# Sparse attention with the values as the stationary operand for two heads of a group, and probabilities scaled before they are transposed

## The chip, the cores and the metric

The kernel runs on 1 core of one Trainium2 chip. The metric is the device time of one execution in microseconds (us). Before the change it was 1943.29 us, the median of 3 runs (1943.13 to 1945.08).

## The reference, cut to what matters

Two transformer blocks on 512 tokens of 1024 channels, all in float32. The change lies in the sparse attention (NSA) of the second block: 16 query heads of 64 channels in 4 groups, each group with its own keys and values, and three branches whose results are gated and summed.

```python
p_cmp = masked_softmax(einsum('bghtd,bngd->bghtn', qg, k_cmp), cmp_end[None, :] <= t[:, None])
o_cmp = einsum('bghtn,bngd->btghd', p_cmp, v_cmp)            # 31 compressed blocks
p_sel = masked_softmax(einsum('bghtd,bgtkd->bghtk', qg, k_g), pos <= t)
o_sel = einsum('bghtk,bgtkd->btghd', p_sel, v_g)             # selected blocks
p_win = masked_softmax(einsum('bghtd,bkgd->bghtk', qg, k_w), wmask)
o_win = einsum('bghtk,bkgd->btghd', p_win, v_w)              # window of 512
o = g[..., 0:1] * o_cmp + g[..., 1:2] * o_sel + g[..., 2:3] * o_win
return o.reshape(B, QB, G * Hg * dk) @ w_out
```

With 512 tokens all 8 blocks of 64 keys are selected and the window covers everything, so the selected and the window branch are both plain causal attention, with keys and values of their own.

## The kernel before, in words

Everything is written out by hand for five engines with semaphores; each engine does its instructions in the order of the program. Token tiles are 128 rows (`t` = 0 to 3). Float32 precision is kept by splitting an operand into a high part (rounded to fp32r) and a low part (the rest), so that most products are two or three matmuls.

The stage of the change has two halves. In the first, the projections are made and the compressed branch runs: for each `t` TensorE makes block scores, VectorE softens them (`soften`), ScalarE takes the exponential (`block_exp`), TensorE transposes (`block_turn`) and multiplies by the compressed values (`block_values`), and VectorE (`finish`, L2290) divides, gates and writes the result into `ot`, tokens on the partitions. Keys go to `hT`/`hL` (high and low), in between (`key_low`), values to `nv` with the high part in columns 0 to 63 and the low part in 64 to 127.

The second half is `pair_attention_stage` (L825). A *unit* is one head, one query tile `t`, one of the two branches, with 128·(t+1) keys; a *pair* is the two branches of the same head and tile. There are 64 pairs, in the order head outermost and `t` = 0, 1, 2, 3 inside. Each pair goes through these steps, and the engines take a pair at step `s` as follows:

- TensorE: `turn(s-1)` (transposes of the probabilities, L864), `values(s-2)` (L877, L878: the transposed probabilities are stationary, `nv` moves), `scores(s+1)` (L853, six matmuls);
- VectorE: maximum of the scores of pair `s` (L922), low parts of the transposed probabilities of pair `s-1` (L929), then for pair `s-3` the reciprocal (L934), the gate (L936) and the scaling of the result (L940);
- ScalarE: high parts of pair `s-1` (L900), exponentials of pair `s` with their sums (L909);
- GpSimd adds the branches and the two halves of the value columns into `ot` (L962 to L964).

TensorE's `turn` of a unit waits until the low part of the unit two before it is made, since both use one PSUM bank (`pe.wait_ge(low, v_ - 1)`).

After that stage all engines meet, and `turn_split_stage` transposes `ot` (32 transposes, L685), with ScalarE and VectorE splitting it into `hT` and `hL`; the product with `nsa_w_out_2` (`token_stage`) reads those.

Of the kernel before, what the change touches and what calls it, by code (L numbers as in the profile page):

```python
# [27 lines left out]
P = 128  # L28
# [131 lines left out]
def build(nc, w, out):  # L160

    ctx = ExitStack()
    with ctx:
# [326 lines left out]
        def token_stage(block, name, actT, kt, chunks, evac, engines, tiles=NT, norm_gain=None, norm_dst=None,  # L490
                        banks=((0, 1, 2, 3), (4, 5, 6, 7)), ready=no_wait, vacant=no_wait, before_last=None,
                        norm_bufs=(None, None)):
# [8 lines left out]
            with ExitStack() as sc:  # L501
# [6 lines left out]
                def _(pe):  # L508
                    for c, (n0, per, width, wname) in enumerate(slots):
# [8 lines left out]
                        def products(s, kk, wh, wl, t):  # L518
# [6 lines left out]
                            return product(bank[banks[c % 2][t]][:, 0:width], (actT[0][:, k, tok_], actT[1][:, k, tok_]),  # L525
# [298 lines left out]

        def pair_attention_stage(block, name, pairs, scratch, keys_ready, blocks_ready):  # L825

            prob, probT, probL, put = scratch
            nprob, nT, nL, nput = (t.shape[1] for t in scratch)
            n = len(pairs)
            with ExitStack() as sc:
                scored, peaked, exped, turned, high, low, summed, divided, collected, chain, chain_g = (
                    sem(f"{name}_{s}", sc)
                    for s in ("scored", "peaked", "exped", "turned", "high", "low", "summed", "divided", "collected",
                              "chain", "chain_g"))
                npeak = [stat[:, 20 + 2 * i:22 + 2 * i] for i in range(2)]  # L840
                total = [stat[:, 24 + 2 * i:26 + 2 * i] for i in range(4)]
                by = [stat[:, 32 + 2 * i:34 + 2 * i] for i in range(2)]

                @block.tensor
                def _(pe):
                    def scores(p):
                        keys_ready(pe, p)
                        if p >= 2:
                            pe.wait_ge(exped, 2 * p - 2)
                        for b, unit in enumerate(pairs[p]["units"]):  # L850
                            sc_ = unit["scores"]
                            for j, (c0, cn, lhsT, rhs) in enumerate(sc_):
                                mm = nc.tensor.matmul(bank[2 * (p % 2) + b][:, c0:c0 + cn], lhsT=lhsT, rhs=rhs,  # L853
                                                      start=(j == 0), stop=(j == len(sc_) - 1))
                        mm.then_inc(scored, 1)

                    def turn(p):
                        for b, unit in enumerate(pairs[p]["units"]):
                            v_ = 2 * p + b
                            pe.wait_ge(exped, v_ + 1)  # L860
                            if p >= 1:
                                pe.wait_ge(low, v_ - 1)
                            for j, (c0, _) in enumerate(unit["keys"]):
                                mm = nc.tensor.transpose(bank[4 + b][:, j * P:(j + 1) * P],  # L864
                                                         prob[:, v_ % nprob, c0:c0 + P], ident)
                            mm.then_inc(turned, 1)

                    def values(p):
                        if p >= 2:
                            pe.wait_ge(divided, p - 1)  # L870
                        for b, unit in enumerate(pairs[p]["units"]):
                            v_ = 2 * p + b
                            pe.wait_ge(low, v_ + 1)
                            to, keys = bank[6 + p % 2][:, b * P:(b + 1) * P], unit["keys"]
                            for j, (_, val) in enumerate(keys):
                                cut = slice(j * P, (j + 1) * P)
                                nc.tensor.matmul(to, lhsT=probT[:, v_ % nT, cut], rhs=val, start=(j == 0), stop=False)  # L877
                                mm = nc.tensor.matmul(to[:, 0:HD], lhsT=probL[:, v_ % nL, cut], rhs=val[:, 0:HD],  # L878
                                                      start=False, stop=(j == len(keys) - 1))
                            mm.then_inc(summed, 1)  # L880

                    scores(0)
                    blocks_ready(pe)
                    for s in range(n + 2):
                        if 1 <= s <= n:
                            turn(s - 1)
                        if s >= 2:
                            values(s - 2)
                        if s + 1 < n:
                            scores(s + 1)  # L890

                @block.scalar
                def _(a):
                    for s in range(n + 1):
                        for v_ in ((2 * s - 2, 2 * s - 1) if s >= 1 else ()):
                            a.wait_ge(turned, v_ + 1)
                            if v_ >= nT:
                                a.wait_ge(summed, v_ - nT + 1)
                            k = len(pairs[v_ // 2]["units"][v_ % 2]["keys"]) * P
                            nc.scalar.activation(probT[:, v_ % nT, 0:k], bank[4 + v_ % 2][:, 0:k], ACT.Copy).then_inc(high, 1)  # L900
                        for b in range(2 if s < n else 0):
                            v_, wd = 2 * s + b, pairs[s]["units"][b]["width"]
                            if b == 0:
                                a.wait_ge(peaked, s + 1)
# [1352 lines left out]
        def _(v):  # L2257
# [82 lines left out]
            for t in range(NT):  # L2340
                values_out(0, t)
# [187 lines left out]
```

## Time and profile before

| | |
|---|---|
| median of 3 runs | 1943.29 us |
| profiled execution: its own time | 1944.18 us |
| profiled execution: span of the trace | 1942.2 us |
| mean granted TensorE clock | 0.977 |
| busy, TensorE matmul | 1865.9 us (96%) |
| busy, TensorE weight load | 1552.2 us (80%) |
| busy, VectorE | 681.9 us (35%) |
| busy, ScalarE | 705.7 us (36%) |
| busy, GpSimd | 771.7 us (40%) |

The span is what the trace covers; the execution's own time has 2 us more around it. Engines are named PE (TensorE matmul), PEld (its weight loads), DVE (VectorE), ACT (ScalarE), POOL (GpSimd), SP (the queue that issues DMAs). The recorded durations of matmuls overlap, since they are pipelined; how fast they follow each other is read from the starts of consecutive rows. The attention stage of the change lies at 1141 to 1320 us of the span.

### The profile page before, as it was taken

The numbers are of one execution on the slowest core, as the hardware profiler recorded it, in microseconds if no ns is written. First come the engines' busy times: TensorE is split into PE (matmuls) and PEld (weight loads), VectorE is DVE, ScalarE is ACT, GpSimd is POOL, SyncE is SP. The second block draws the span as 40 slices with busy tenths as digits, with TensorE's granted clock in tenths as the row PEclk, the third lists the DMA queues.
The fourth block names the chain that finished last, engine by engine and source line by source line (L and its number), as shares of the span: only waits on it lengthen the run. The fifth ranks groups of instructions, "written<-read, shape, count | busy, mean of one in ns | idle before, by whom it ended". The sixth has DMA issues, their size and how long they took to land. (4 is left out here: it accounts for less than half of the span.)

```text
span 1942.2 us, 24139 instructions
## 1 busy us (share of the span) xinstructions
PE 1865.9 (96%) x9390; PEld 1552.2 (80%) x9390; DVE 681.9 (35%) x1240; ACT 705.7 (36%) x1355; POOL 771.7 (40%) x530
## 2 busy tenths in 40 slices
PE   6999999999999999999899989999999999999998
PEld 4988776778877888888688879997887778888886
DVE  2443334341532110110355368884302343303322
ACT  3233434232333221232444246764433333313322
POOL 2443322324444444444346224443461234444542
PEclk8999999999999999999999889999999999999999
DMA  6222121113343323332334130002341222333331
GB/s 215 87 77 65 45 60 42 47 55 95 109 152 87 98 92 93 98 98 98 87 102 134 44 87 2 1 2 88 101 148 55 65 76 87 97 99 98 97 105 48
DMA packets 222880, 161.92 MB, mean 83 GB/s; under 512 B 9768, under 2 KB 197296, under 8 KB 222768
## 3 DMA queue, kind: packets, MB, share of 16 engines
q1 hardware_dynamic: 221712, 159.32, 27.1%
q8 instruction: 75, 1.23, 0.3%
q10 hardware_dynamic: 1056, 1.06, 0.2%
q14 instruction: 37, 0.30, 0.0%
HBM read 156.15 MB, written 2.11 MB: 81 GB/s over the span
## 5 line engine op out<-in xcount | busy, mean ns | idle before, releaser
L300 POOL TENSOR_TENSOR w_low<-ring,w_high 128x1024 fp32r<-128x1024 f32 (+2 forms) x303 | 681.5, 2254 | 932.2 <-ACT w_high L292 932.2
L313 PE MATMUL psum<-hT,w_high 128*128 128x512 f32 x1232 | 492.1, 399 | 10.1 <-PEq L177 6.4
L314 PE MATMUL psum<-hL,w_high 128*128 128x512 f32 x1232 | 485.2, 394 | 0.0
L315 PE MATMUL psum<-hT,w_low 128*128 128x512 f32 x1232 | 484.9, 394 | 0.0
L292 ACT ACTIVATE w_high<-ring 128x1024 fp32r<-128x1024 f32 (+2 forms) x303 | 296.8, 981 | 511.2 <-PE psum L315 511.2
L313 PEld LDWEIGHTS psum<-hT,w_high 128*128 128x128 f32 x1232 | 234.9, 191 | 63.7 <-issue 11.7
L315 PEld LDWEIGHTS psum<-hT,w_low 128*128 128x128 f32 x1232 | 234.5, 190 | 50.2
L314 PEld LDWEIGHTS psum<-hL,w_high 128*128 128x128 f32 x1232 | 235.0, 191 | 47.4
L313 PE MATMUL psum<-w_high,ffn_act 128*128 128x512 f32 x352 | 139.1, 395 | 0.0
L315 PE MATMUL psum<-w_high,ffn_act 128*128 128x512 f32 x352 | 138.9, 395 | 0.0
L314 PE MATMUL psum<-w_low,ffn_act 128*128 128x512 f32 x352 | 138.9, 395 | 0.0
L313 PE MATMUL psum<-w_high,hT 128*128 128x512 f32 (+2 forms) x384 | 132.1, 344 | 3.6 <-POOL w_low L300 3.0
L990 DVE TENSOR_TENSOR x<-x,psum 128x512 f32<-128x512 f32 x56 | 36.0, 683 | 271.2 <-PE psum L315 271.2
L314 PE MATMUL psum<-w_low,hT 128*128 128x512 f32 (+2 forms) x384 | 130.6, 340 | 0.0
L315 PE MATMUL psum<-w_high,hL 128*128 128x512 f32 (+2 forms) x384 | 130.6, 340 | 0.0
L1940 DVE TENSOR_TENSOR ffn_ac<-ffn_sl,psum 128x512 f32<-128x512 f32 x44 | 30.3, 688 | 277.0 <-PE psum L315 277.0
L313 PEld LDWEIGHTS psum<-w_high,hT 128*128 128x128 f32 x384 | 73.4, 191 | 12.7 <-POOL w_low L300 4.2
L315 PEld LDWEIGHTS psum<-w_high,hL 128*128 128x128 f32 x384 | 73.3, 191 | 7.8
L314 PEld LDWEIGHTS psum<-w_low,hT 128*128 128x128 f32 x384 | 73.5, 191 | 7.5
L314 PEld LDWEIGHTS psum<-w_low,ffn_act 128*128 128x128 f32 x352 | 66.3, 188 | 15.5
L315 PEld LDWEIGHTS psum<-w_high,ffn_act 128*128 128x128 f32 x352 | 66.3, 188 | 15.4
L313 PEld LDWEIGHTS psum<-w_high,ffn_act 128*128 128x128 f32 x352 | 66.3, 188 | 15.4
(360 smaller groups left out, 2691.1 us busy)
## 6 DMA issues: line engine op xcount, KB each, us to landing
ring<-in_w_in SPq DMA_DIRECT2D x58, 512.0 KB, 3.6
ring<-in_ffn_w_up SPq DMA_DIRECT2D x44, 512.0 KB, 3.7
ring<-in_w_gate SPq DMA_DIRECT2D x22, 512.0 KB, 3.8
ring<-in_w_up SPq DMA_DIRECT2D x22, 512.0 KB, 3.8
ring<-in_w_down SPq DMA_DIRECT2D x20, 512.0 KB, 3.5
ring<-in_ffn_w_down SPq DMA_DIRECT2D x20, 512.0 KB, 3.6
ring<-in_nsa_w_in SPq DMA_DIRECT2D x18, 512.0 KB, 3.6
ring<-in_ca_wkv SPq DMA_DIRECT2D x16, 512.0 KB, 3.8
```

What stands on the lines that cost most here:

```text
L292: nc.scalar.activation(tile_view(w_high, n, SPLIT), tile_view(ring, n, RING), ACT.Copy).then_inc(w_hi, 1)
L300: nc.gpsimd.tensor_tensor(tile_view(w_low, n, SPLIT), tile_view(ring, n, RING), tile_view(w_high, n, SPLIT), ALU.subtract).then_inc(w_lo, 1)
L313: nc.tensor.matmul(ps, lhsT=sh, rhs=mh, start=first, stop=False)
L314: nc.tensor.matmul(ps, lhsT=sh, rhs=ml_, start=False, stop=False)
L315: return nc.tensor.matmul(ps, lhsT=sl, rhs=mh, start=False, stop=last)
L990: return nc.vector.tensor_tensor(dst, dst, ps, ALU.add)
L1940: nc.vector.tensor_tensor(ac[:, f % 2, :], sl[:, f % 2, :], bank[2 * ((pair0 + f) % 4) + 1][:, :], ALU.mult).then_inc(acted, 1)
```

## The change

The pairs are made otherwise: a pair is now two neighbouring heads of one group, with the same tile and the same branch, so that both units share keys and values. The order is group, `t`, half of the group (`hp`), branch (`b`); two consecutive pairs give one result of two heads. In `values` the value tile `nv` is stationary, and the transposed probabilities of the two heads move together, 256 columns at a time; the result comes out transposed (channels on the partitions), which is what the following product needs. So `ot` becomes `oT`, the 32 transposes of `turn_split_stage` are gone, and the chunks of `oT` are split into `hT`/`hL` inside the stage as they get ready (`chunk_high` on ScalarE, a subtraction on GpSimd, the last two on VectorE after the stage), in places given by `place`.

Since tokens are now columns, division and gate can't follow the product: GpSimd multiplies every unit's probabilities by the reciprocal sum and the gate before `turn` (L2404), and `turn` waits for that. VectorE takes the reciprocal of the pair just exponentiated. The values lag the scores by one pair more. The compressed branch is changed in the same way (`norm_blocks` before `block_turn`, `finish` only copies).

```diff
-            def finish(t):
+            def norm_blocks(t):
+                sv_ = cscores[:, t % 2, :, :]
                 v.wait_ge(c_exped, t + 1)
...
                 link(nc.vector.tensor_tensor(stat[:, 100:116], stat[:, 80:96], gates[:, t, :, 0], ALU.mult))
+                nc.vector.tensor_tensor(sv_, sv_, stat[:, 100:116].unsqueeze(2).to_broadcast([P, NSA_H, 32]),
+                                        ALU.mult).then_inc(c_scaled, 1)
+
+            def finish(t):
                 v.wait_ge(c_summed, t + 1)
                 for b in range(2):
...
+                    ins = nc.vector.tensor_copy(oT[:, 4 * b:4 * b + 4, q_tile(t)],
+                                                bank[4 + b].rearrange("p (c n) -> p c n", n=P))
                 ins.then_inc(c_done, 1)
...
             soften(3)
-            for i in range(2, 8):
+            for i in range(2, 4):
+                key_low(i)
+            norm_blocks(3)
+            for i in range(4, 8):
                 key_low(i)
             finish(2)
             finish(3)
...
+        npairs = [(g, t, hp, b) for g in range(NSA_G) for t in range(NT) for hp in range(2) for b in range(2)]
...
+            def turn(p):
+                t = npairs[p][1]
+                for v_ in (2 * p, 2 * p + 1):
+                    pe.wait_ge(p_scaled, v_ + 1)
+                    if v_ >= 2:
+                        pe.wait_ge(p_low, v_ - 1)
+                    for j in range(t + 1):
+                        mm = nc.tensor.transpose(bank[4 + v_ % 2][:, j * P:(j + 1) * P], nprob[:, v_ % 6, j * P:(j + 1) * P], ident)
+                    mm.then_inc(p_turned, 1)
+
+            def values(p):
...
+                    if not last:
+                        mm = nc.tensor.matmul(to, lhsT=nv[:, j, kb, :], rhs=nprobT[:, at_:at_ + 2, cut], start=first, stop=False)
+                    mm = nc.tensor.matmul(to[0:HD], lhsT=nv[:, j, kb, 0:HD], rhs=nprobL[:, at_:at_ + 2, cut],
+                                          start=False, stop=False)
...
+            for s in range(n_np + 3):
+                if s >= 3:
+                    values(s - 3)
+                if 1 <= s <= n_np:
+                    turn(s - 1)
+                if s + 1 < n_np:
+                    scores(s + 1)
...
+        @block.vector
+        def _(v):
+            link = Chain(v, p_chain)
+            for s in range(n_np + 4):
+                if s < n_np:
+                    wd = (npairs[s][1] + 1) * P
+                    v.wait_ge(p_scored, s + 1)
...
+                    nc.vector.tensor_reduce(np_peak[s % 2], psum[:, 2 * (s % 2):2 * (s % 2) + 2, 0:wd], AXX,
+                                            ALU.max, negate=True).then_inc(p_peaked, 1)
+                for v_ in ((2 * s - 4, 2 * s - 3) if 2 <= s < n_np + 2 else ()):
...
+                    v.wait_ge(p_high, v_ + 1)
...
+                    nc.vector.tensor_tensor(nprobL[:, v_ % 4, 0:(t + 1) * P], bank[4 + v_ % 2][:, 0:(t + 1) * P],
+                                            nprobT[:, v_ % 4, 0:(t + 1) * P], ALU.subtract).then_inc(p_low, 1)
+                if s < n_np:
+                    v.wait_ge(p_exped, 2 * s + 2)
...
+                    nc.vector.reciprocal(np_recip[s % 3], np_total[s % 3]).then_inc(p_inverted, 1)
+                if s >= 4 and s % 2 == 0:
...
+                    v.wait_ge(p_summed, 2 * o + 2)
...
+                    for dst, src in halves:
+                        ins = nc.vector.tensor_tensor(dst, src[0:HD], dst, ALU.add)
+                    link(ins)
+                    for dst, src in halves:
+                        ins = nc.vector.tensor_tensor(dst, src[HD:P], dst, ALU.add)
+                    ins.then_inc(p_added, 1)
...
+        @block.gpsimd
+        def _(g_):
+            for v_ in range(2 * n_np):
...
+                nc.gpsimd.tensor_scalar(nprob[:, v_ % 6, 0:wd], nprob[:, v_ % 6, 0:wd], np_recip[v_ // 2 % 3][:, v_ % 2:v_ % 2 + 1],
+                                        gates[:, t, h, 1 + kb // 4:2 + kb // 4], ALU.mult, ALU.mult).then_inc(p_scaled, 1)
...
-        turned_o = turn_split_stage(block, "oT", [(tok(ot, c * P), (hT[:, c, :], hL[:, c, :])) for c in range(8)])
```

ScalarE's order in the new stage is: at step `s` the high parts of pair `s-2`, then the exponentials of pair `s`, which wait for its maximum.

TensorE in the middle of the stage of before, the step that transposes a pair at `t` = 3 (`const,nprob` are transposes, `nv,nprobT` and `nv,nprobL` the values, `hT,nq`, `hL,nq` and `const_r` the scores with their mask):

```order
L864 MATMUL psum<-const,nprob 128x128 x8
L877 MATMUL psum<-nv,nprobT 128x128
L878 MATMUL psum<-nv,nprobL 128x64
...
L853 MATMUL psum<-hT,nq 128x256
L853 MATMUL psum<-hL,nq 128x256
L853 MATMUL psum<-const_r 128x128
```

The same engine after the change, one step at `t` = 3:

```order
L2306 MATMUL psum<-nprobT,nv 128x256
L2307 MATMUL psum<-nprobL,nv 64x256
...
L2291 MATMUL psum<-const,nprob 128x128 x8
L2279 MATMUL psum<-hT,nq 128x512
L2280 MATMUL psum<-hL,nq 128x512
L2281 MATMUL psum<-const_r 128x128
```

The values now stand ahead of the transposes, are half as many and twice or four times as wide; the transposes stand directly ahead of the next scores.

VectorE, the step of before whose maximum is of a pair at `t` = 3 (maximum, low parts, then three instructions for a pair three back):

```order
L922 TENSOR_REDUCE stat<-psum 128x2
L929 TENSOR_TENSOR nprobL<-psum,nprobT 128x384 x2
L934 RECIPROCAL stat<-stat 128x2
L936 TENSOR_TENSOR stat<-stat,ngate 128x2
L940 TENSOR_TENSOR nput<-psum,stat 128x256
```

And two steps of after (the `oT` rows are there in every second step only):

```order
L2367 TENSOR_REDUCE stat<-psum 128x2
L2374 TENSOR_TENSOR nprobL<-psum,nprobT 128x512 x2
L2380 RECIPROCAL stat<-stat 128x2
L2388 TENSOR_TENSOR oT<-psum,oT 64x128 x2
L2391 TENSOR_TENSOR oT<-psum,oT 64x128 x2
L2367 TENSOR_REDUCE stat<-psum 128x2
```

What moved here does not show in the rows' kinds but in their pairs: the low parts behind a maximum are now those of the pair two before it (before: one before it), and the reciprocal is that of the same pair (before: three before it).

## Rows read from the trace of the kernel before

**Rows 1.** Busy time by engine in two stretches, granted clock, DMA share, GB/s.

```profile
1141.00:1320.00 179.00, 175.22 (x1346) 159.29 (x1344) 147.93 (x386) 123.05 (x384) 69.47 (x190) 0.99 0.03 8
1126.00:1141.00 15.00, 8.60 (x33) 6.82 (x33) 11.82 (x19) 5.97 (x10) 2.34 (x1) 0.68 0.78 193
```

**Rows 2.** PE in order of time: start, duration, line, operands.

```profile
1179.40 0.60 PE L864 MATMUL psum<-const,nprob 128*128 128x128 f32 x4
1179.76 0.31 PE L877 MATMUL psum<-nv,nprobT 128*128 128x128 f32 x1
...
1180.20 0.48 PE L853 MATMUL psum<-hT,nq 128*128 128x512 f32 x1
...
1181.33 0.22 PE L853 MATMUL psum<-const_r 128*128 128x128 f32 x1
```

**Rows 3.** PE in order of time: scores of a pair at t = 0; 256 columns, elsewhere.

```profile
1204.69 0.31 PE L853 MATMUL psum<-hT,nq 128*128 128x128 f32 x1
...
1205.28 0.27 PE L853 MATMUL psum<-const_r 128*128 128x128 f32 x1
...
1078.67 0.28 PE L313 MATMUL psum<-w_high,hT 128*128 128x256 f32 x1
1078.79 0.28 PE L314 MATMUL psum<-w_low,hT 128*128 128x256 f32 x1
```

**Rows 4.** Groups by line and shape, 1141 to 1320: busy, mean ns, idle before.

```profile
L877 PE MATMUL psum<-nv,nprobT 128*128 128x128 f32 x320 | 77.4, 308 | 0.9 <-DVE nput L940 0.9
L962 POOL TENSOR_TENSOR nput<-nput 128x128 f32<-128x128 f32 x64 | 29.3, 458 | 104.5 <-DVE nput L940 104.4
L929 DVE TENSOR_TENSOR nprobL<-psum,nprobT 128x512 fp32r<-128x512 f32 x32 | 22.1, 692 | 3.6 <-ACT nprobT L900 3.4
L964 POOL TENSOR_TENSOR ot<-ot,nput 128x64 f32<-128x64 f32 x63 | 20.3, 322 | 4.9
L922 DVE TENSOR_REDUCE stat<-psum 128x2 f32<-128x1024 f32 x16 | 19.4, 1215 | 1.4 <-PE psum L853 1.4
L929 DVE TENSOR_TENSOR nprobL<-psum,nprobT 128x128 fp32r<-128x128 f32 x32 | 9.2, 287 | 7.3 <-PE psum L878 7.0 <-ACT nprobT L900 0.2
L922 DVE TENSOR_REDUCE stat<-psum 128x2 f32<-128x256 f32 x16 | 6.6, 416 | 0.3 <-DVE ot L2300 0.3
```

**Rows 5.** DVE in order of time: the maximum and the low parts behind it.

```profile
1160.24 1.21 DVE L922 TENSOR_REDUCE stat<-psum 128x2 f32<-128x1024 f32 x1
1161.37 1.01 DVE L929 TENSOR_TENSOR nprobL<-psum,nprobT 128x384 fp32r<-128x384 f32 x2
```

**Rows 6.** ACT in order of time: two exponentials at t = 0, then at t = 3.

```profile
1143.74 0.37 ACT L909 ACTIVATE nprob<-psum,stat 128x128 f32<-128x128 f32 x1 [10.00 <-DVE stat L922]
...
1144.34 0.20 ACT L909 ACTIVATION_READ_ACCUMULATOR nprob<-psum,stat 128x1 f32 x1
...
1161.49 0.69 ACT L909 ACTIVATE nprob<-psum,stat 128x512 f32<-128x512 f32 x1
...
1162.74 0.20 ACT L909 ACTIVATION_READ_ACCUMULATOR nprob<-psum,stat 128x1 f32 x1
```

**Rows 7.** All engines in order of time, before and behind the stage's start.

```profile
1133.81 2.34 POOL L300 TENSOR_TENSOR w_low<-ring,w_high 128x1024 fp32r<-128x1024 f32 x1 [14.51 <-ACT w_high L292]
1133.98 2.20 DVE L2294 TENSOR_SCALAR stat<-stat,const 128x16 f32<-128x16 f32 x1
...
1136.43 1.29 DVE L2300 TENSOR_TENSOR ot<-psum,stat 128x512 f32<-128x512 f32 x2
...
1137.87 3.75 PE L2136 MATMUL psum<-vcmp,cpT 128*128 128x256 f32 x8 [5.71 <-DVE ot L2300]
...
1143.28 0.42 DVE L922 TENSOR_REDUCE stat<-psum 128x2 f32<-128x256 f32 x1 [0.26 <-DVE ot L2300]
```

**Rows 8.** The stage's last maximum, and the first matmul of the next product.

```profile
1311.69 1.22 DVE L922 TENSOR_REDUCE stat<-psum 128x2 f32<-128x1024 f32 x1
...
1327.09 0.48 PE L313 MATMUL psum<-w_high,hT 128*128 128x512 f32 x1
```

More of the change, by code:

```diff
@@ L524, in products @@
                                 ready(pe, k)
-                            return product(bank[banks[c % 2][t]][:, 0:width], (actT[0][:, k, tok_], actT[1][:, k, tok_]),
+                            return product(bank[banks[c % 2][t]][:, 0:width], (actT[0][:, place[k], tok_], actT[1][:, place[k], tok_]),
                                            (wh[:, kk, :], wl[:, kk, :]), k == 0, k == kt - 1)
@@ L2395, in keys_ready @@
-        def keys_ready(pe, p):
-            if p % (NT * HPG) == 0:
-                pe.wait_ge(k_twice[p // (NT * HPG)], 64)
-        def blocks_ready(eng):
-            eng.wait_ge(c_done, NT)
-        pair_attention_stage(block, "nsa", nsa_pairs, scratch, keys_ready, blocks_ready)
+        npairs = [(g, t, hp, b) for g in range(NSA_G) for t in range(NT) for hp in range(2) for b in range(2)]
+        n_np = len(npairs)
+        (p_scored, p_peaked, p_exped, p_inverted, p_scaled, p_turned, p_high, p_low, p_summed, p_added, p_chain, o_high, o_low) = (
+            sem(f"np_{k}", nsa) for k in
+            ("scored", "peaked", "exped", "inverted", "scaled", "turned", "high", "low", "summed", "added", "chain", "o_high", "o_low"))
@@ new lines, in chunk_high, with chunks_at, _ @@
+        def chunk_high(a, c):
+            a.wait_ge(p_added, 8 * (c // 2) + 8)
+            copy(False, hT[:, place[c], :], oT[:, c, :]).then_inc(o_high, 1)
+        def chunks_at(s):
+            return [2 * (s // 16) - 2 + (s % 16 - 6) // 4] if s >= 16 and s % 16 in (6, 10) else []
+        @block.scalar
+        def _(a):
+            for s in range(n_np + 2):
+                for v_ in ((2 * s - 4, 2 * s - 3) if s >= 2 else ()):
+                    t = npairs[v_ // 2][1]
+                    a.wait_ge(p_turned, v_ + 1)
+                    if v_ >= 4:
+                        a.wait_ge(p_summed, v_ // 2 - 1)
+                    nc.scalar.activation(nprobT[:, v_ % 4, 0:(t + 1) * P], bank[4 + v_ % 2][:, 0:(t + 1) * P],
+                                         ACT.Copy).then_inc(p_high, 1)
+                if s < n_np:
+                    wd = (npairs[s][1] + 1) * P
+                    a.wait_ge(p_peaked, s + 1)
+                    for i in range(2):
+                        v_ = 2 * s + i
+                        if v_ >= 6:
+                            a.wait_ge(p_turned, v_ - 5)
+                        if i == 0 and s >= 3:
+                            a.wait_ge(p_inverted, s - 2)
+                        nc.scalar.activation(nprob[:, v_ % 6, 0:wd], bank[2 * (s % 2) + i][:, 0:wd], ACT.Exp,
+                                             bias=np_peak[s % 2][:, i:i + 1], accum_out=np_total[s % 3][:, i:i + 1]).then_inc(p_exped, 1)
+                    for c in chunks_at(s):
+                        chunk_high(a, c)
+            for c in (6, 7):
+                chunk_high(a, c)
```

234 lines of the change are left out of this document (79 added, 155 removed).

## The prediction, made before the changed kernel ran

> **What bounds the kernel now.** I read the busy time by stretch first. In the attention stage, 1141 to 1320 us, PE is busy 175.22 of 179 us, DVE 147.93, ACT 123.05, POOL 69.47, and the clock is at 0.99 [rows 1]. A busy PE may only be a pipelined one, so next I read how its rows follow each other. Four transposes take 1179.40 to 1179.76, 0.09 us each; then four value matmuls take until 1180.20, 0.11 each; then the scores of a pair at t = 3 take until 1181.33 + 0.22 = 1181.55 [rows 2]. Nothing stands idle between the three: before, PE's own work sets the pace. From the first maximum at 1143.28 [rows 7] to the last at 1311.69 [rows 8] there are 63 steps in 168.4 us, 2.67 each.
>
> **What the change takes off PE.** A pair at tile t had 4(t+1) value matmuls (a L877 and a L878 for each key tile and unit; 320 of L877 in all [rows 4]), at 0.11 us. It now has 2(t+1) of 256 columns, and two matmuls of 256 columns follow each other by 0.12 us [rows 3]. That is 0.20 us less per key tile of a pair, 160 such, 32 us in all. The 32 transposes behind the stage go too. If PE still set the pace, the gain would be large. So the question is what the new order of waits allows.
>
> **The loop that the new order closes.** At VectorE's step s stand: maximum of pair s, low parts of pair s-2, reciprocal of pair s, and in every second step four additions into oT. TensorE has values(s-3), turn(s-1), scores(s+1). turn(s-1) needs the PSUM bank that the low parts of pair s-2 still read. Those stand behind the maximum of pair s, which needs scores(s), the last thing TensorE did. So from one maximum to the next everything is in series: maximum(s), low parts(s-2), turn(s-1) of the second unit, scores(s+1), maximum(s+1). Call it loop C. Before, the low parts of pair s-2 were made one step earlier, and the maximum could hide behind PE's values.
>
> Its terms, for t = 0 and 3 from rows, t = 1 and 2 on the line between:
> - maximum to start of the low parts: recorded duration less 0.08 (1160.24 to 1161.37 is 1.13 for a duration of 1.21 [rows 5]). Durations 0.416 and 1.215 [rows 4] give 0.34, 0.60, 0.87, 1.13.
> - two low parts: twice 0.287 to 0.692 [rows 4] less 0.08 (the row x2 has 1.01 for 384 columns [rows 5]): 0.49, 0.76, 1.03, 1.30.
> - hop to PE: 0.05, an estimate.
> - transposes of the second unit: 0.09, 0.18, 0.27, 0.36 [rows 2]. Those of the first hide under its partner's low part.
> - scores until the maximum can start: 1204.69 to 1205.28 + 0.27 is 0.86 at t = 0 [rows 3], 1.35 at t = 3 [rows 2]; with 0.04 for the hop 0.90, 1.06, 1.23, 1.39.
>
> Sums: 1.87, 2.65, 3.45, 4.23 us a pair.
>
> **The second loop.** The reciprocal of pair s waits for both exponentials of pair s, and maximum(s+1) stands behind it. Call it loop B: maximum, hop 0.03, two exponentials (1143.74 to 1144.34 + 0.20 is 0.80; 1161.49 to 1162.74 + 0.20 is 1.45 [rows 6]; so 0.80, 1.02, 1.23, 1.45), hop 0.05, reciprocal 0.10, and in every second step the additions. These are 64 x 128 from PSUM and SBUF; the nearest row is L929 at 128 columns, 0.287 [rows 4]. Four of them, the third waiting for the second, are 0.21 + 0.33 + 0.21 + 0.21 = 0.96. Loop B is 1.40, 1.88, 2.36, 2.85 in a step without and 2.36, 2.84, 3.32, 3.81 with additions.
>
> The longer loop sets each step; half of the steps have additions. t = 0: (1.87 + 2.36)/2 = 2.12. t = 1: (2.65 + 2.84)/2 = 2.75. t = 2: 3.45. t = 3: 4.23. Together 12.55 for four pairs, 16 times 200.8 us for 64 pairs. From first to last maximum one step at t = 3 less and 0.5 less for the first two steps, which have no low parts: **196.1 us against 168.4, +27.7**.
>
> **GpSimd's scaling.** The trace has no tensor_scalar on POOL. The nearest rows are its two-input adds: 458 ns at 128 columns, 322 at 64 [rows 4], so 0.186 + 2.125 ns a column: 0.46 to 1.27 us a unit. The other bound is DVE's pace for one unit, about half of that, 0.29 to 0.69 [rows 4]. I take the upper. It is not in the loop: at t = 3 the reciprocal of pair s-1 is done 3.0 us after maximum(s-1) (loop B), the second low part of pair s-2 is done 4.23 + 2.43 = 6.66 after it, and two units need 2.54 of these 3.66 us. At t = 0 it is 0.92 us of 1.3. So either bound costs nothing inside; in the drain it is 2.5 against 1.4 us.
> The Trainium skill (GPSIMD Engine Reference, Engine selection) says that elementwise work belongs on VectorE, that GpSimd is about half as fast with two inputs and roughly at line rate with one. The rows agree for two inputs (1.27 against 0.69). By its one-input rule a unit of 512 columns would be an estimated 0.6 us and the drain 1.3 us shorter; the loop would not notice.
>
> **Ahead of the stage.** Before, the last block values started at 1137.87, after PE had waited 5.71 us for the result copy at 1136.43 + 1.29 [rows 7]. DVE had lost 2 us on the way: L2294 took 2.20 us beside POOL's L300, which started 0.17 earlier and ended with it [rows 7]. Now this normalization stands before four of the key splits, when POOL is idle, costs one 512-column multiply more (0.69 [rows 4]), and the copy ends at about 1136.5. The first maximum comes 1.5 us earlier, at 1141.8.
> The Trainium skill (SBUF, Who interferes with whom) says that a VectorE tensor_scalar in a 2-port mode and a GpSimd instruction exclude each other for their whole length, and that a VectorE instruction with at most one SBUF input outside these modes is free of it. By that, L2294's stall agrees, and the new additions (one input from PSUM) and low parts are not held up by POOL's scaling; held up by it, each would cost up to a unit's scaling.
>
> **Behind the stage.** Before, 1311.69 to 1327.09, 15.4 us [rows 8], with the transposes. After, from the last maximum: 1.22 + 1.45 + 0.16 and hops, 2.9; scaling 2.5 (upper bound); transposes, high part, low part 1.9 (0.53 + 0.60 + 0.69); values of 8 matmuls 1.1; additions 1.05; two chunks on ACT 1.2; one subtraction 0.69; meeting of engines 0.4: with hops 12. PE idles some microseconds in it and begins the next product at the lower clock, as it does after the idle stretch at 1126 to 1141, where the clock was 0.68 [rows 1]: 2 us. Sum 14, **-1.4**.
>
> **Sum.** +27.7 - 1.5 - 1.4 = +24.8 us on an execution that took 1944.18 (span 1942.2), 0.9 above the median. On the median: 1943.3 + 24.8 = **1968 us**, 1.3% slower.
>
> **The rivals.**
> 1. *PE or DVE load sets the pace after all* (faster). For it: PE at 98% before. Load by t on PE: scores 0.65 to 1.19, transposes 0.18 to 0.72, values 0.24 to 0.96, sum 1.07 to 2.87. On DVE: 1.33 to 2.93, sum over four 8.52, times 16 less a step 133 us: 35 less than 168.4, so 1905. Against it: the loop follows from the order of waits alone. 4%.
> 2. *Loop C does not bind, loop B alone does* (faster, the likeliest case on that side). Its place is DVE's reciprocal behind the exponentials. The mean of its steps is 1.88, 2.36, 2.84, 3.33, 10.41, times 16 less a step 163 us: -5 - 3, so 1935. It decides if turn plus scores plus low parts take less than two exponentials: at t = 3 they would have to be 0.9 us shorter than their rows. 5%.
> 3. *The clock falls in the stage.* PE now works 1.07 of 2.12 us at t = 0. Where it was busy 8.60 of 15 us the clock was 0.68 [rows 1]. At half speed turn and scores double: t = 0 would be 2.86 a pair (+0.74), t = 1 3.89 (+1.14), 16 pairs each: +12 for t = 0 alone (1980), +30 for both (1998). Against it: gaps are under 1 us each. 8%.
> 4. *Scaling slower than any row of POOL.* It decides from 1.4 times the upper bound (0.92 of 1.3 us at t = 0). At twice that bound the chain from scaling over turn, scores, maximum, exponentials to the next but one scaling is 9.8 us for two pairs at t = 3, 4.9 against 4.23, and 3.98 against 3.45, 3.06 against 2.75, 2.17 against 2.12 below it: 16 x 1.55 gives +25, so 1993. 4%.
>
> **How the numbers follow.** My case 77%, own range 1956 to 1982 (0.1 us a step more or less is 6 us; the 0.08 of overlap, if it is missing three times a step, 15). Rivals 9% on the fast side, 12% on the slow side; 2% for none of them. Range with part of rivals 3 and 4: 1956 to 1986. A measurement of this kernel tells 0.2%, about 4 us. Faster 8%, same 2%, slower 90%.
>
> **What would show it.** Right: the stage from first to last maximum near 196 us; PE busy well under DVE's share of a step; steps of about 4.2 us at t = 3 with DVE idle before the maximum on PE's scores and PE idle before the second unit's transposes on DVE's low parts; matmuls of 256 columns 0.12 apart; POOL's units 1.3 us or less at 512 columns; no L685. Wrong: steps at t = 3 of 3.3 (loop B) or 2.9 (load); transposes waiting for POOL (rival 4); a granted clock under 0.9 in the stage (rival 3).

## The result, and the profile after

The changed kernel took 1983.89 us (median of 4 runs, 1982.85 to 1985.04); the kernel before, on the same chip, 1943.21 (1942.79 to 1945.08). The ratio is 1.0209, with a 95% interval of 1.0197 to 1.0222: 2.1% slower, +40.7 us where +24.8 was forecast. The direction and the mechanism were forecast, the size was not: 1984 lies above the 1956 to 1982 of the forecast's own case, and inside the 1956 to 1986 only because that range took in part of rivals 3 and 4.

| | before | after |
|---|---|---|
| span of the trace | 1942.2 | 1983.2 us |
| mean granted clock | 0.977 | 0.969 |
| first maximum of the stage | 1143.28 | 1141.91 us |
| last maximum | 1311.69 | 1353.31 us |
| first matmul of the next product | 1327.09 | 1365.25 us |

The span grew by 41.0 us. Ahead of the stage 1.4 us were won (1143.28 - 1141.91). From first to last maximum it takes 211.4 us instead of 168.4: +43.0. From there to the next product it is 11.94 us instead of 15.40: -3.5. That product then starts at half pace, worth +2.3 (below). These sum to +40.4; 0.6 is spread elsewhere.

Busy time of the whole execution, after; PE is less busy than before, and the time is longer:

```profile
PE 1850.1 (93%) x9070; PEld 1529.9 (77%) x9070; DVE 682.7 (34%) x1238; ACT 702.9 (35%) x1355; POOL 785.7 (40%) x472
```

The stage after by stretches (the view of [rows 1]): first the whole of it, then four pairs each at t = 0, 1, 2 and 3 in its middle. The next to last three numbers are the granted clock, the DMA share and GB/s.

```profile
1141.91:1353.31 211.40, 152.22 (x972) 130.06 (x973) 142.87 (x370) 119.44 (x382) 82.29 (x132) 0.90 0.03 8
1194.52:1205.10 10.58, 8.39 (x66) 7.29 (x64) 7.64 (x24) 5.75 (x24) 3.67 (x9) 1.00 0.01 2
1205.10:1218.13 13.03, 9.99 (x50) 8.66 (x49) 7.84 (x24) 6.92 (x25) 5.84 (x10) 0.61 0.00 1
1218.13:1232.40 14.27, 9.60 (x66) 8.16 (x65) 9.96 (x25) 8.49 (x25) 6.55 (x10) 1.00 0.00 1
1232.40:1248.94 16.54, 11.69 (x82) 9.80 (x81) 12.09 (x24) 9.87 (x24) 5.55 (x9) 1.00 0.00 0
```

PE was busy 98% of the stage before [rows 1]; now it is 72% (152.22 of 211.40), and no other engine is above 68% (DVE, 142.87). No engine is full any more, so the time is in waits. (The forecast wanted PE well under DVE as a sign of being right. By these busy times PE is still the fuller of the two over the stage, and under DVE only at t = 2 and 3, by 0.4 us in a stretch.) The waits of the stage after (engine, tile, line, what ended the wait; total us, times, longest):

```profile
POOL nprob L2404 <- DVE stat L2380: 136.3, 64, 6.0
ACT nprob L2351 <- DVE stat L2367: 94.7, 64, 7.3
...
PE psum L2291 <- DVE nprobL L2374: 59.0, 62, 1.8
DVE stat L2367 <- PE psum L2281: 38.9, 43, 1.8
DVE stat L2380 <- ACT nprob L2351: 26.5, 58, 0.9
```

The third to the fifth line are the forecast: transposes (L2291) wait for low parts 59 us, the maximum for scores 38.9 (loop C), the reciprocal for the exponentials 26.5 (loop B). POOL's and ACT's long waits are those of engines with little to do. The groups of the stage after, by shape:

```profile
L2307 PE MATMUL psum<-nprobL,nv 128*64 128x256 f32 x160 | 39.7, 292 | 0.0
L2306 PE MATMUL psum<-nprobT,nv 128*128 128x256 f32 x128 | 37.6, 318 | 0.8 <-DVE nprobL L2374 0.8
...
L2404 POOL TENSOR_SCALAR nprob<-nprob,stat,ngate 128x512 f32<-128x512 f32 x32 | 24.3, 768 | 44.0 <-DVE stat L2380 44.0
L2404 POOL TENSOR_SCALAR nprob<-nprob,stat,ngate 128x128 f32<-128x128 f32 x32 | 14.0, 448 | 30.2 <-DVE stat L2380 30.2
L2391 DVE TENSOR_TENSOR oT<-psum,oT 64x128 f32<-64x128 f32 x64 | 18.8, 294 | 1.5
L2388 DVE TENSOR_TENSOR oT<-psum,oT 64x128 f32<-64x128 f32 x64 | 17.5, 273 | 1.7 <-PE psum L2310 1.3
```

The value matmuls are there at half the number; a scaling at 512 columns takes 0.77 us, not 1.27. The loop itself can be read in the rows of VectorE after, at the border from t = 3 to t = 0:

```profile
1197.57 0.42 DVE L2367 TENSOR_REDUCE stat<-psum 128x2 f32<-128x256 f32 x1 [0.25 <-PE psum L2281]
1198.02 1.29 DVE L2374 TENSOR_TENSOR nprobL<-psum,nprobT 128x512 fp32r<-128x512 f32 x2
1199.23 0.15 DVE L2380 RECIPROCAL stat<-stat 128x2 f32<-128x2 f32 x1
1200.42 0.42 DVE L2367 TENSOR_REDUCE stat<-psum 128x2 f32<-128x256 f32 x1 [1.03 <-PE psum L2281]
```

and in those of PE beside it:

```profile
1199.46 0.30 PE L2291 MATMUL psum<-const,nprob 128*128 128x128 f32 x1 [0.30 <-DVE nprobL L2374]
1199.51 0.30 PE L2279 MATMUL psum<-hT,nq 128*128 128x128 f32 x1
```

Maximum at 1197.57, low parts until 1199.31, the transpose that waited for them at 1199.46, scores from 1199.51, next maximum at 1200.42: 1.74 us on VectorE, 0.15 between, 0.96 on TensorE, one after the other, 2.85 in all. This step also shows what the forecast left out: the maximum is 256 wide (t = 0), the low parts behind it 512 wide (t = 3).

### The profile page after: what moved, and what is told of

Same layout as the page of the kernel before. It is cut to its first block and busy times, and to the rows that moved or that the text cites. A ratio compares the mean times of both kernels' runs of the same rounds, so it can differ in the third digit from the quotient of the medians.

```text
span 1983.2 us, 23391 instructions
## 1 busy us (share of the span) xinstructions
PE 1850.1 (93%) x9070; PEld 1529.9 (77%) x9070; DVE 682.7 (34%) x1238; ACT 702.9 (35%) x1355; POOL 785.7 (40%) x472
## 5 line engine op out<-in xcount | busy, mean ns | idle before, releaser
L315 PEld LDWEIGHTS psum<-hT,w_low 128*128 128x128 f32 x1232 | 234.2, 190 | 50.3
L2404 POOL TENSOR_SCALAR nprob<-nprob,stat,ngate 128x128 f32<-128x128 f32 (+3 forms) x128 | 76.6, 608 | 136.3 <-DVE stat L2380 136.3
L2291 PE MATMUL psum<-const,nprob 128*128 128x128 f32 x320 | 57.6, 301 | 60.2 <-DVE nprobL L2374 59.0
L2351 ACT ACTIVATE nprob<-psum,stat 128x128 f32<-128x128 f32 (+3 forms) x128 | 66.4, 523 | 94.7 <-DVE stat L2367 94.7
L2291 PEld LDWEIGHTS psum<-const,nprob 128*128 128x128 f32 x320 | 36.9, 148 | 80.3 <-issue 70.7
L313 PEld LDWEIGHTS psum<-w_high,hT 128*128 128x128 f32 x384 | 74.1, 193 | 16.9 <-POOL w_low L300 4.5
```

The lines of the kernel that those rows point to most:

```text
L313: nc.tensor.matmul(ps, lhsT=sh, rhs=mh, start=first, stop=False)
L315: return nc.tensor.matmul(ps, lhsT=sl, rhs=mh, start=False, stop=last)
L2291: mm = nc.tensor.transpose(bank[4 + v_ % 2][:, j * P:(j + 1) * P], nprob[:, v_ % 6, j * P:(j + 1) * P], ident)
L2351: nc.scalar.activation(nprob[:, v_ % 6, 0:wd], bank[2 * (s % 2) + i][:, 0:wd], ACT.Exp, bias=np_peak[s % 2][:, i:i + 1], accum_out=np_tota ...
L2404: nc.gpsimd.tensor_scalar(nprob[:, v_ % 6, 0:wd], nprob[:, v_ % 6, 0:wd], np_recip[v_ // 2 % 3][:, v_ % 2:v_ % 2 + 1], gates[:, t, h, 1 + ...
```

## The experiments

Theory: the serial loop C through maximum, low parts, transposes and scores takes the time, with loop B (maximum, exponentials, reciprocal, additions) behind it. Rivals: TensorE's amount of work, GpSimd's scaling, the clock. Ratios are against the kernel before on the same chip. The experiments ran on three chips; on these and on that of the result the kernel before took 1943.2 to 1944.6 us, so a difference between two of the runs below can hold about a microsecond that is the chips'; the times from first to last maximum, read in the traces, tell it closer.

**e1_scores_first: the scores of the next pair go ahead of the transposes.** The low parts no longer stand between two scores.

```diff
                 if s >= 3:
                     values(s - 3)
-                if 1 <= s <= n_np:
-                    turn(s - 1)
                 if s + 1 < n_np:
                     scores(s + 1)
+                if 1 <= s <= n_np:
+                    turn(s - 1)
```

> The changed kernel, with scores(s+1) ahead of turn(s-1) in TensorE's step. Theory: the loop from the maximum over the low parts, the second unit's transposes and the next scores (loop C) sets the steps at t = 2 and 3; without transposes in it only the reciprocal behind the exponentials (loop B) and VectorE's load remain: steps of about 2.1, 2.6, 3.0 and 3.5 us at t = 0 to 3, 64 of them 180 us against 211 in the changed kernel, so 1952 us. Rival (GpSimd's scaling or the slower clock alone sets the steps): within 5 us of 1984.

Measured: 1943.84 us (1942.13 to 1945.01), 1.0001 [0.9991, 1.001]. Two blocks of TensorE's program in another order are worth 40 us, the whole loss. (That holds also the price of the clock in loop C, some 5 us by e6 below; e1 doesn't pay it.) The stretches of four pairs at t = 1 and t = 3 in it:

```profile
1235.77:1245.66 9.89, 6.76 (x50) 5.70 (x48) 7.66 (x25) 6.47 (x26) 5.37 (x9) 1.00 0.00 1
...
1257.48:1271.21 13.73, 10.94 (x80) 9.58 (x79) 11.93 (x26) 9.61 (x25) 5.87 (x8) 1.00 0.00 0
```

The waits of its stage, where a wait of the maximum for the scores is no longer among the large ones:

```profile
PE psum L2291 <- DVE nprobL L2374: 35.3, 33, 2.0
DVE stat L2380 <- ACT nprob L2351: 26.2, 58, 0.9
```

Its steps now are those of loop B alone. At t = 1, 2, 3 they alternate between 3.08, 3.57, 4.04 us with additions and 1.86, 2.34, 2.82 without. The forecast had 1.88, 2.36, 2.85 for loop B without additions, which is right to 0.03, and 0.96 more with them; measured is 1.22 more. So it came out faster than expected but at the time of loop B, not below it.

**e2_both: e1, and the reciprocal of a pair goes one step later.** Now the maximum no longer waits for exponentials either.

```diff
+                r = s - 1
+                if 0 <= r < n_np:
+                    v.wait_ge(p_exped, 2 * r + 2)
+                    ...
+                    nc.vector.reciprocal(np_recip[r % 3], np_total[r % 3]).then_inc(p_inverted, 1)
                 for v_ in ((2 * s - 4, 2 * s - 3) if 2 <= s < n_np + 2 else ()):
...
-                if s < n_np:
-                    v.wait_ge(p_exped, 2 * s + 2)
-                    ...
-                    nc.vector.reciprocal(np_recip[s % 3], np_total[s % 3]).then_inc(p_inverted, 1)
```

> Both edits: scores(s+1) ahead of turn(s-1), and the reciprocal of pair s-1 behind the maximum of pair s. Theory: neither loop is left and VectorE's load sets the steps, 1.4, 2.0, 2.5 and 3.0 us, 143 us and some waits for 64 pairs, 150 against 211: 1923 us, 20 faster than the kernel before the change. Rival (something else of the new stage, as the scaling or the clock, holds it): above 1950.

Measured: 1929.84 us (1928.95 to 1931.06), 0.9928 [0.9912, 0.9945]. It is faster than both kernels, by 13.6 us than the one before and by 54 than the changed one. Its four stretches, t = 0 to 3:

```profile
1219.26:1228.41 9.15, 8.31 (x70) 7.76 (x69) 7.64 (x25) 6.03 (x25) 4.02 (x8) 1.00 0.01 2
1228.41:1237.34 8.93, 6.50 (x46) 5.45 (x46) 7.66 (x26) 6.65 (x26) 4.21 (x9) 1.00 0.01 2
1237.34:1247.93 10.59, 9.35 (x63) 7.85 (x63) 9.77 (x25) 8.57 (x26) 6.32 (x11) 1.00 0.01 2
1247.93:1260.17 12.24, 11.16 (x80) 9.71 (x81) 11.80 (x25) 9.80 (x26) 7.17 (x10) 1.00 0.00 0
```

At t = 3 VectorE is busy 11.80 of 12.24 us. Its rows there stand back to back:

```profile
1247.93 1.21 DVE L2367 TENSOR_REDUCE stat<-psum 128x2 f32<-128x1024 f32 x1
1249.06 0.15 DVE L2374 RECIPROCAL stat<-stat 128x2 f32<-128x2 f32 x1
1249.13 1.09 DVE L2380 TENSOR_TENSOR nprobL<-psum,nprobT 128x384 fp32r<-128x384 f32 x2
1250.14 0.57 DVE L2389 TENSOR_TENSOR oT<-psum,oT 64x128 f32<-64x128 f32 x2
1250.74 0.60 DVE L2392 TENSOR_TENSOR oT<-psum,oT 64x128 f32<-64x128 f32 x2
1251.38 1.23 DVE L2367 TENSOR_REDUCE stat<-psum 128x2 f32<-128x1024 f32 x1
```

So the two loops are gone and an engine's load bounds the wide steps. It missed the expected 1923 by 7: over the four stretches (40.9 us) VectorE is busy 36.9, and most of the other 4 us (2.8) lie at the narrow ones, t = 0 and 1.

**e3_recip_late: the second edit of e2 alone**, scores still behind the transposes.

> The changed kernel, with VectorE's reciprocal of pair s-1 behind the maximum of pair s instead of ahead of it; TensorE's order is unchanged. Theory: loop C binds at t = 2 and 3 and is not touched, and scaling now starts a maximum later (1.2 us at t = 3), which the transposes may feel: gain at t = 0 and 1 alone, between 0 and 12 us, so 1972 to 1984. Rival (loop B alone is what costs): the steps fall to VectorE's load, 145 to 155 us for the stage, so about 1925.

Measured: 2020.38 us (2014.28 to 2021.63), 1.0387 [1.0369, 1.0406]: 36.5 us slower than the changed kernel where no loss was expected. The rows tell why. The step from the last pair at t = 2 to the first at t = 3, in the order of time of VectorE:

```profile
1245.64 1.23 DVE L2367 TENSOR_REDUCE stat<-psum 128x2 f32<-128x1024 f32 x1 [2.23 <-PE psum L2281]
1246.79 0.15 DVE L2374 RECIPROCAL stat<-stat 128x2 f32<-128x2 f32 x1
...
1250.09 1.22 DVE L2367 TENSOR_REDUCE stat<-psum 128x2 f32<-128x1024 f32 x1 [1.10 <-PE psum L2281]
```

of GpSimd:

```profile
1247.05 1.30 POOL L2405 TENSOR_SCALAR nprob<-nprob,stat,ngate 128x384 f32<-128x384 f32 x2 [1.88 <-DVE stat L2374]
```

and of TensorE:

```profile
1247.76 1.19 PE L2291 MATMUL psum<-const,nprob 128*128 128x128 f32 x6 [1.40 <-POOL nprob L2405]
1248.71 0.48 PE L2279 MATMUL psum<-hT,nq 128*128 128x512 f32 x1
```

With the reciprocal behind the maximum, GpSimd's scaling starts only there, and the transposes that wait for it stand ahead of the scores. A third loop closes: maximum, reciprocal, scaling of two units, transposes, scores, maximum, 4.45 us here. The expectation had named the delay (scaling starts a maximum later, "which the transposes may feel") but had given it no price. The maximum now waits 103.6 us for scores in this run, where it waited 38.9 in the changed kernel. Part of the loss is the clock on this longer loop: the stretches at t = 2 took 15.95 us at 1.00 and 18.01 at 0.73. With e1's order the same edit pays 14 us, without it it costs 36.5.

**e4_values_128: the changed kernel with every value matmul split into two of 128 columns.** It undoes the halving of TensorE's value work and keeps all else.

```diff
-                        mm = nc.tensor.matmul(to, lhsT=nv[:, j, kb, :], rhs=nprobT[:, at_:at_ + 2, cut], ...)
-                    mm = nc.tensor.matmul(to[0:HD], lhsT=nv[:, j, kb, 0:HD], rhs=nprobL[:, at_:at_ + 2, cut], ...)
+                    for i in range(2):
+                        ti = sum_of(o)[:, i * P:(i + 1) * P]
+                            mm = nc.tensor.matmul(ti, lhsT=nv[:, j, kb, :], rhs=nprobT[:, at_ + i, cut], ...)
+                        mm = nc.tensor.matmul(ti[0:HD], lhsT=nv[:, j, kb, 0:HD], rhs=nprobL[:, at_ + i, cut], ...)
```

> The changed kernel, with every value matmul of 256 columns split into two of 128, one a head: PE gets its old number of value matmuls back, 640 instead of 320, and nothing else changes. Theory: the values stand in PE's idle time beside the maximum and the low parts; they cost nothing (up to 3 us), and the fuller PE may keep the clock up at t = 1 and win up to 6 us: 1976 to 1987. Rival (PE's work sets the pace): 160 times 0.2 us, 32 us slower, 2016.

Measured: 1984.2 us (1982.85 to 1985.61), 1.0208 [1.0192, 1.0223], the changed kernel's 1.0209. What the change saves on TensorE is worth nothing there. A stretch at t = 1 of it, to be held against the 9.99 busy of 13.03 us of the changed kernel:

```profile
1205.55:1218.58 13.03, 10.74 (x61) 10.01 (x59) 7.84 (x24) 6.91 (x25) 5.86 (x10) 0.61 0.01 3
```

**e5_both_values_128: the same split in e2**, where no loop covers it.

> The kernel of e2_both (1929.8 us), with every value matmul of 256 columns split into two of 128, one a head. It asks what the halved number of value matmuls is worth once the two loops are gone. Theory: in e2_both VectorE's load sets the steps, and PE at t = 3 (2.9 us a pair) is just under it; with 0.20 us more a key tile PE needs 3.7 us at t = 3, 2.9 at t = 2, so the stage goes from 161 to about 175 us: 1943 us, the time of the kernel before. Rival (PE's matmuls are off the path there too): within 3 us of 1930.

Measured: 1932.32 us (1932.0 to 1933.44), 0.9944 [0.9929, 0.9959]. Only 2.5 us slower than e2, where 13 were expected. Its last stretch at t = 3:

```profile
1248.59:1260.76 12.17, 12.02 (x106) 11.01 (x106) 11.62 (x24) 9.63 (x26) 7.04 (x10) 1.00 0.01 1
```

PE is now full (12.02 of 12.17), and VectorE too, and the stretch takes what it took in e2. The cost lies at t = 0 instead: 9.91 us with PE busy 9.51, where e2 took 9.15 with 8.31, in three of the four stretches. The halving is worth 2.5 us even in the best version (2.7 from first to last maximum): at t = 3 VectorE's load stands just below TensorE's old one. This is the rival of the expectation, within 3 us of 1930. So the matmuls are not what makes e2 the fastest. Its first maximum comes at 1141.28, its last at 1298.56 and the next product at 1310.94: 2.0 us ahead of the stage, 11.1 in it and 3.0 behind it are won on the kernel before, and 2.3 lost to the clock. Of the 11.1 the halving explains 2.5; how the rest divides was not tried.

**e6_pe_kept_busy: four idle 256-column matmuls ahead of the transposes at t = 0 and 1**, once the bank that they write is free.

```diff
+                if 3 <= s < n_np - 1 and npairs[s - 1][1] <= 1:
+                    pe.wait_ge(p_exped, 2 * s)
+                    for _ in range(4):
+                        nc.tensor.matmul(bank[2 * ((s + 1) % 2)][:, 0:2 * P], lhsT=ident_r, rhs=nq[:, 0, 0:2 * P], start=True, stop=True)
                 if 1 <= s <= n_np:
                     turn(s - 1)
```

> The changed kernel, with four idle matmuls of 256 columns (result overwritten, unused) put in front of the transposes at t = 0 and 1, where PE waits for VectorE. They need 0.48 us at the full clock. Theory: the slow steps at t = 1 come from the lower clock (0.56 to 0.73 there); with PE kept busy the clock stays up, a stretch of four pairs at t = 1 goes from 12.8 to about 11.4 us, 5 to 7 us in all: 1978 us. Rival (t = 1 is slow for another reason): no change, or up to 10 us slower because the added work lies on the path.

Measured: 1977.69 us (1975.94 to 1978.87), 1.0176 [1.0161, 1.0191], 6.2 us faster than the changed kernel with more work for TensorE. Its stretch at t = 1:

```profile
1203.63:1215.22 11.59, 8.59 (x66) 7.57 (x65) 7.84 (x25) 6.75 (x25) 5.79 (x10) 1.00 0.01 3
```

The clock is 1.00 (full, 2.4 GHz) instead of 0.61, and the stretch 11.59 us instead of 12.75 to 13.03; the stretches at the other t are the same to 0.02, but for the first of the stage (9.13 against 8.85). So rival 3 came true at t = 1, for some 5 us in four stretches. e7 below shows the same without added matmuls: two of its stretches at t = 1 had a clock of 1.00 and took 11.61 us, the other two had 0.52 and 0.63 and took 13.79 and 13.93. (0.61 is the mean of a stretch over both levels, 1.2 and 2.4 GHz.)

**e7_scaling_twice: GpSimd scales every unit twice**, first into an unused tile.

```diff
+                nc.gpsimd.tensor_scalar(waste[:, v_ % 2, 0:wd], nprob[:, v_ % 6, 0:wd], ...).then_inc(p_waste, 1)
                 nc.gpsimd.tensor_scalar(nprob[:, v_ % 6, 0:wd], nprob[:, v_ % 6, 0:wd], ...).then_inc(p_scaled, 1)
```

> The changed kernel, with GpSimd's scaling of every unit made twice, the first time into an unused tile, so that each unit costs GpSimd 0.90 to 1.54 us instead of 0.45 to 0.77. Theory: scaling has slack in the loop: two units at t = 3 need 3.1 us of 3.7, at t = 0 1.8 us of 1.3 to 2.3: 0 to 8 us slower, from t = 0 and 1 and the drain, so 1984 to 1992. Rival (scaling sets the steps): the stage grows by most of the added 78 us of GpSimd work, over 2010.

Measured: 1988.48 us (1985.97 to 1988.92), 1.0229 [1.0214, 1.0245]: +4.6 us for doubled work. Between the two profiled executions it is 3.5: 2.0 between first and last maximum (213.4 against 211.4) and 1.0 from there to the next product (12.93 against 11.94), where nothing covers the scaling. The stage in it, and four pairs at t = 0:

```profile
1141.00:1355.00 214.00, 150.47 (x973) 127.84 (x973) 143.81 (x370) 119.64 (x382) 154.91 (x256) 0.93 0.03 9
1196.99:1207.96 10.97, 8.47 (x66) 7.31 (x64) 7.65 (x25) 5.75 (x24) 7.79 (x17) 1.00 0.01 1
```

POOL is busy 155 us instead of 82, and the stretches at t = 2 and 3 still take 14.27 and 16.54. There the scaling has its slack, as forecast. At t = 0 it has not: those stretches take 0.38 us more than in the changed kernel (10.97 against 10.58) and the first of the stage 1.5, 2.6 together; the 2.0 is what is left after t = 1 came out 0.6 shorter through the clock.
The Trainium skill (SBUF, Who interferes with whom) says that a VectorE instruction with one SBUF input outside the 2-port modes does not contend with GpSimd. This run agrees: beside twice the scaling the low parts of 512 columns still take 684 ns and the additions 273 and 294, as in the changed kernel.

**e8_half_additions: the changed kernel without the two additions of L2391** (the half of the result that comes from the low parts of the values is left out).

> The changed kernel without the two additions of each result's low-value half (L2391), so part of the result is left out. Theory: every second step at t = 0 and 1 is set by loop B with its additions; they fall by 0.6 us, the steps at t = 2 and 3, set by loop C, stay: 8 to 12 us faster, 1974 us. Rival (additions hide everywhere): within 3 us of 1984. Rival (they are on the path in every second step): 19 us faster, 1965.

Measured: 1972.4 us (1970.51 to 1974.17), 1.0149 [1.0132, 1.0166], -11.5 us, where 10 were expected and 19 would have meant that additions stand fully in the path of every second step. A stretch falls by 0.64 us at t = 0 (9.94), by 1.11 at t = 1 at full clock (10.48 against e6's 11.59), by 0.58 at t = 2 (13.69), where no gain was expected, and by 0.09 at t = 3 (16.45). In the stage itself it is 9.2 us (202.2 against 211.4). Another 2.2 lie ahead of it, at 1139.69 instead of 1141.91, where the edit changes nothing: in the changed kernel and the ten runs, which share this front, the first maximum came between 1139.69 and 1142.67. So a microsecond there, the forecast's included, is no finding. Two of its stretches at t = 1, with the same instructions, and another clock:

```profile
1201.45:1211.93 10.48, 6.73 (x50) 5.60 (x49) 6.66 (x21) 6.74 (x25) 5.77 (x10) 1.00 0.00 1
1252.02:1264.34 12.32, 9.19 (x50) 7.92 (x49) 6.66 (x21) 6.95 (x25) 5.76 (x10) 0.72 0.00 1
```

That is the price of the clock in one kernel: 1.84 us in four pairs.

**e9_narrow_wide_mixed and e10_order_0231: e2 with the pairs in another order.** e9 takes group, half, tile, branch, so that only two pairs of a width follow each other; e10 is the same with tiles in the order 0, 2, 3, 1.

```diff
-        npairs = [(g, t, hp, b) for g in range(NSA_G) for t in range(NT) for hp in range(2) for b in range(2)]
+        npairs = [(g, t, hp, b) for g in range(NSA_G) for hp in range(2) for t in range(NT) for b in range(2)]
```

> The kernel of e2_both (1929.8 us) with the pairs in the order group, half, tile, branch instead of group, tile, half, branch, so that two pairs of a width follow each other and not four. Theory: with neither loop left, a step is as long as the slowest engine's share in it, and the engines hold pairs of different age (values three back); where the width falls from 512 to 128 the old wide work meets narrow work and its steps are long, and there are now twice as many such falls, but the work is spread more evenly: between 5 us faster and 10 us slower, 1925 to 1940. Rival (VectorE's sum alone sets the stage): within 2 us of 1930.

> As e9_narrow_wide_mixed, with the tiles in the order 0, 2, 3, 1, so that the width falls in two steps instead of one. Theory: the meeting of old wide work with narrow work is softened, 0 to 5 us faster than e9_narrow_wide_mixed. Rival: the same as e9_narrow_wide_mixed within 2 us, since the sums are the same.

Measured: e9 1933.16 us (1932.12 to 1934.77), 0.9946 [0.9931, 0.9961]; e10 1930.13 (1929.46 to 1931.1), 0.9929 [0.9912, 0.9945]. e9 lies in its expected range, some 3 us above e2; e10 is e2 again. But the softened jump is not shown to be the reason: from first to last maximum e9 takes 159.28 us and e10 158.98, both longer than e2's 157.28. Most of e10's lead on e9 lies behind the last maximum, where it ends with pairs at t = 1: from there to the next product it takes 9.97 us, where e9 and e2 take 12.38. The order of widths is no large lever.

## Why the prediction was right in direction and short in size

**Right, and shown.** Loop C sets most of the steps: e1 takes it out and 40 us go. Loop B is the next and its terms were right to 0.03 us without additions; e2 takes it out and 14 more go. The saving on PE lies beside the loop (e4: nothing). The scaling has slack (e7; twice the work costs nothing at t = 2 and 3). The front came at 1141.91 against 1141.8, closer than its spread between runs (e8) allows to claim. The drain to the first product matmul took 11.94 us against 12, by luck, since errors cancel in it: the scaling is 1.0 us shorter than taken, while the last subtractions are two (1.29 us together) where one was counted, and four additions take 1.21 instead of 1.05. The next product's start at the lower clock was put at 2:

```profile
1369.65 0.63 PE L314 MATMUL psum<-w_low,hT 128*128 128x512 f32 x1
1370.08 0.55 PE L315 MATMUL psum<-w_high,hL 128*128 128x512 f32 x1
1370.47 0.39 PE L313 MATMUL psum<-w_high,hT 128*128 128x512 f32 x1
1370.69 0.39 PE L314 MATMUL psum<-w_low,hT 128*128 128x512 f32 x1
```

Some 11 matmuls follow each other by 0.43 instead of 0.23 us, about 2.3. Front, drain and clock together: forecast -2.9, measured -2.6.

**The step that failed is the stage's sum, 196.1 us against 211.4.** By the width of the maximum (four stretches each, first to last maximum):

| | forecast | measured | |
|---|---|---|---|
| t = 0 | 33.4 | 40.6 | +7.2 |
| t = 1 | 44.0 | 51.6 | +7.6 |
| t = 2 | 55.2 | 57.1 | +1.9 |
| t = 3 | 63.4 | 62.2 | -1.3 |

- *The additions.* The forecast took their pace from L929, with overlaps of 0.08, as 0.96 us for four. Measured is 0.30 each, 1.22 in a step (e1's difference between its two kinds of steps, three times alike). With the widths as in the point after next, this turns 50.3 us for 16 pairs into 51.6: 5.5 in all.
- *The clock at t = 1.* 51.6 us against 46.4 (4 x 11.59 in e6): 5.2. The forecast gave this 8%, and put it at t = 0 alone or at both, not at t = 1 alone. Its sign, a granted clock under 0.9 in the stage, stood on the border at 0.90.
- *The widths in a step.* The forecast gave each step low parts of its own width, while they belong to the pair two before and the next scores to the pair behind. Where t goes from 3 to 0 this makes the first two steps 3.05 and 2.85 us instead of 2.36 and 1.87, and where it goes up it makes them shorter. Reworked with the same terms, four pairs become 10.0, 10.9, 13.6 and 15.8 us instead of 8.5, 11.0, 13.8 and 16.9, together 50.3 where the forecast had 50.2: this explains where the errors of t = 0 and t = 3 lie, and is worth nothing in the sum.
- *Hops of loop C.* In the rows at the border above the low parts start 0.45 us after the start of the maximum (0.34 was taken), and the transpose 0.15 after their end (0.05). The first of the two is so in every second step only; in the steps between it is the 0.34 that was taken. So 0.1 to 0.2 us is missing in a step that loop C sets. Against the reworked 51.6 us with the measured additions, 16 pairs take 53.0 at full clock (10.58 + 11.59 + 14.27 + 16.54): 1.35 more, 5.4 in all. The forecast had this in its own range (0.1 us a step is 6 us).

Less 1.2 for the first stretch, which was shorter than assumed (8.85 against 10.58, where 0.5 was taken off), this gives 5.5 + 5.2 + 5.4 - 1.2 = 14.9, against a miss of 15.3. Additions and clock are shown by runs of their own (e1 and e8, e6). The hops are the remainder, seen in rows but not tried.

**The rivals.** 1 (load sets the pace) fell with e4; it is true only of e2, and there of the wide steps, where VectorE is the fuller. 2 (loop B alone) fell; e1 is what it would have been, 1944 where 1935 was put, with the additions again too small. 3 held in part. 4 (scaling) fell, with the double work of e7 and on its price, 0.77 us at 512 columns.
The Trainium skill (GPSIMD Engine Reference, Engine selection) gives one-input work roughly line rate there, by which the estimate was 0.6; the trace's 0.77 stands nearer to it than to the two-input bound of 1.27, and decides.

**What stays open.** In e2 the stretches at t = 0 and 1 take 18.1 us for 15.3 of VectorE's work. e9 and e10 show that the order of widths is not the main part. In e2's trace of these two stretches VectorE's low parts wait 1.6 us in four waits for ScalarE's high parts, and the transposes that those come from had waited 2.6 us for GpSimd's scaling, which the late reciprocal starts later. So the chain behind the scaling is the likely rest; no run took it out.

## What to carry to other kernels

Before an operation is made cheaper or moved, write down for each in-order engine what stands between two uses of the same partner: here VectorE's maximum, low parts, TensorE's transposes and scores came to stand in one ring, and an estimated saving of 32 us on the busiest engine paid nothing in it while the order of two blocks was worth 40. In such an order put the instruction that others wait for ahead of the one that waits itself, and check an edit that frees one engine for what it starts later (e3). Pair each step's instructions by the lag with which they run, not by the step's own size, and look at the clock in the stretches with gaps.

## What the runs showed of the hardware that was not expected

- In the changed kernel the granted clock was below full in the first stretch of the stage (0.68) and in the four at t = 1 (0.56 to 0.73). Three of these lie behind one at t = 0 at 1.00 in which PE was busy 8.39 or 8.40 of 10.58 us; behind them, with 9.60 of 14.27 busy at t = 2, it was 1.00 again. More matmuls behind the scores did not help (e4, 0.61); matmuls in the gap ahead of the transposes did (e6, 0.95 to 1.00 in all four). It stands on an edge: with the same instructions e8 has such stretches at 0.55, 1.00, 0.72 and 0.85, e7 at 0.52, 1.00, 0.63 and 1.00. Where the loop does not go through PE, a lower clock costs nothing: e1 has a stretch at t = 1 of 9.88 us at 0.83 and one of 9.89 at 1.00.
- GpSimd's tensor_scalar with two scalars takes 448, 554, 662 and 768 ns at 128, 256, 384 and 512 columns, 0.34 us and 0.83 ns a column: at 512 columns hardly more than VectorE's subtraction (684 ns).
